# Moving layer 1's first adaLN weight group from before layer 0's routing to behind layer 0's last expert weight

### Which function is being tuned?

```python
def ada_mod(cvec, w, b):
    m = jax.nn.silu(cvec) @ w + b              # w: (1024, 6 * 1024) per layer
    return m.reshape(cvec.shape[0], 6, D_MODEL)

for i in range(DEPTH):
    mod = ada_mod(c, w_ada[i], b_ada[i])
    h = modulate(rmsnorm(x, norm_mix[i]), mod[:, 0], mod[:, 1])
    y = mixer(h)                               # by layer: pooling, mLSTM, attention, pooling
    x = x + mod[:, None, 2] * y
    h = modulate(rmsnorm(x, norm_ffn[i]), mod[:, 3], mod[:, 4])
    x = x + mod[:, None, 5] * moe(h, ...)      # router; up to 16 experts of 1024x256, 1024x256, 256x1024
```

### What was edited?

Group 3 leaves the list of groups that stand ahead of layer 0's experts. Its eight units are appended behind the last expert unit of layer 0, and the hold (on the first mLSTM unit) moves eight places on. On TensorE unit 0 is used before the last round's hidden transpose, unit 1 before its down projection, units 2 to 7 between that and the combine, and the transpose of the group's rows after the combine. The row copy on ScalarE stands ahead of the scaling of gathered rows, the addition on VectorE behind the residual. Bank 7, in which the group accumulates, becomes the last bank that the combine uses in layer 0.

```diff
         ADA_MIXER = [(), (4, 5, 6), (8, 9, 10), ()]
-        ADA_WINDOW = [(3,), (7,), (11,), ()]
+        ADA_TAIL = [(3,), (), (), ()]
+        ADA_WINDOW = [(), (7,), (11,), ()]
...
-            hold[len(units) + 3 * (NE - 1)] = (yg_in[NT - 1], 32 * (L + 1))
+            hold[len(units) + 3 * (NE - 1) + KC * len(ADA_TAIL[L])] = (yg_in[NT - 1], 32 * (L + 1))
...
             assert len(units) == moe_first[L] + 3 * (NE - 1)
+            ada_units(*ADA_TAIL[L])
...
-        COMBINE = [6, 2, 3, 1, 0, 7, 4, 5]
+        COMBINE = [[6, 7, 3, 1, 0, 2, 4, 5] if g else [6, 2, 3, 1, 0, 7, 4, 5] for g in ADA_TAIL]
...
-                    for c in (1, 2, 3, 0, 4, 5, 6, 7):
+                    for c in (2, 3, 0, 4, 5, 6, 7, 1) if ADA_TAIL[L] else (1, 2, 3, 0, 4, 5, 6, 7):
                         if c == 0:
                             pe.wait_ge(yb_ready, R + ROUNDS)
+                        if c == 1:
+                            for g in ADA_TAIL[L]:
+                                pe.wait_ge(mrow_ready, g + 1)
...
                 gates_ups(ROUNDS - 1)
+                state["u"] += 3 * (NE - 1)
+                for g in ADA_TAIL[L]:
+                    ada(g, 0)
                 turn_hidden(ROUNDS - 1)
+                for g in ADA_TAIL[L]:
+                    ada(g, 1)
                 down(ROUNDS - 1)
-                state["u"] += 3 * (NE - 1)
+                for g in ADA_TAIL[L]:
+                    ada(g, 2, 3, 4, 5, 6, 7)
                 combine()
+                for g in ADA_TAIL[L]:
+                    pe.wait_ge(x_ready, 8 * (n + 1) + 2)
+                    ada_columns(g)
...
                 out(ROUNDS - 1)
+                for g in ADA_TAIL[L]:
+                    mod_rows(g)
                 for t in range(NT):
                     scale(t)
...
                     ins.then_inc(x_ready, 1)
+                for w in ADA_TAIL[L]:
+                    mod_columns(w)
```

More of the change, by code:

```diff
@@ L1005, in combine @@
                 def combine():
-                    bank = [ps[c] for c in COMBINE]
+                    bank = [ps[c] for c in COMBINE[L]]
                     pe.wait_ge(ys_ready, 5 * L + 1)
                     pe.wait_ge(ya_ready, R + ROUNDS)
-                    for c in (1, 2, 3, 0, 4, 5, 6, 7):
+                    for c in (2, 3, 0, 4, 5, 6, 7, 1) if ADA_TAIL[L] else (1, 2, 3, 0, 4, 5, 6, 7):
                         if c == 0:
                             pe.wait_ge(yb_ready, R + ROUNDS)
+                        if c == 1:
+                            for g in ADA_TAIL[L]:
+                                pe.wait_ge(mrow_ready, g + 1)
                         mm(bank[c][:, 0:TOK], ysb[:, (ROUNDS - 1) % 2, c * P:(c + 1) * P], last_a, True, False)
```

### What does the profiler show before the change?

How to read it: one execution, slowest core, us unless ns; L and a number is a source line. 1 busy time by engine, 2 the same in 40 slices (tenths; PEclk the granted TensorE clock), 3 DMA queues, 4 the chain that set the end, 5 groups by cost and what they waited for, 6 DMA issues and landing times.

```text
span 1322.7 us, 24788 instructions
## 1 busy us (share of the span) xinstructions
PE 1200.5 (91%) x10404; PEld 697.5 (53%) x10404; DVE 383.4 (29%) x1218; ACT 316.7 (24%) x716; POOL 122.6 (9%) x188
## 2 busy tenths in 40 slices
PE   4788998789998899899978999999999997789996
PEld 2446544447885554654447643445465444565544
DVE  1345111340004522621132023341451115561113
ACT  1240111231124522211133211230411114401113
POOL 2000100210000000111020000000002111001101
PEclk9898999889999999899989999999999998989998
DMA  9999999794326873898979223891689987658993
GB/s 349 412 421 421 409 413 421 282 350 151 119 96 247 298 314 140 321 409 347 412 271 351 69 96 106 357 363 64 251 344 357 419 359 277 273 214 355 397 390 136
DMA packets 89708, 389.57 MB, mean 295 GB/s; under 512 B 10456, under 2 KB 38604, under 8 KB 53240
## 3 DMA queue, kind: packets, MB, share of 16 engines
q1 hardware_dynamic: 71568, 336.61, 65.2%
q0 software_dynamic: 17456, 51.07, 10.5%
q10 hardware_dynamic: 568, 0.23, 0.1%
HBM read 370.96 MB, written 27.96 MB: 302 GB/s over the span
## 4 chain that ended last, share of the span: by engine, by line
PE 76%; DMA 10%; DVE 5%; SPq 3%; issue 3%; ACT 2%; POOL 1%; POOLq 0%; DVEq 0%; ACTq 0%
PE bank L491 70%; DMA sb_ring<-in_w_ada 3%; PE bank L966 3%; SPq L449 2%; DMA slot_out<-sb_arena,sb_homes 2%; DMA sb_arena<-slot_out,sb_slots 2%; DMA sb_ring<-in_w_exp_up 2%; POOL sb_arena L2132 1%; DVE sb_xT L1994 1%; PE bank L984 1%; DMA slot_out<-sb_arena 1%; DMA sb_arena<-token_rows,sb_rows 1%; PE bank L894 0%; DVE sb_arena L1954 0%; PE bank L1017 0%
## 5 line engine op out<-in xcount | busy, mean ns | idle before, releaser
L491 PE MATMUL bank<-sb_ring,sb_arena 128*32 128x256 f32 (+1 forms) x6112 | 449.9, 429 | 17.3 <-DMA sb_ring<-in_w_exp_down 8.0
L491 PEld LDWEIGHTS bank<-sb_ring,sb_arena 128*32 128x32 f32 x6112 | 212.5, 111 | 197.8 <-issue 108.0
L491 PE MATMUL bank<-sb_arena 128*128 128x128 f32 (+11 forms) x776 | 140.7, 361 | 10.9 <-DVE sb_arena L1840 7.0
L491 PE MATMUL bank<-sb_ring,sb_hT 128*128 128x256 f32 x624 | 140.8, 387 | 6.2 <-ACT sb_hT L1225 6.2
L491 PEld LDWEIGHTS bank<-sb_ring,sb_hT 128*128 128x128 f32 x624 | 120.6, 194 | 26.9 <-issue 9.1
L491 PEld LDWEIGHTS bank<-sb_arena 128*128 128x128 f32 (+2 forms) x776 | 102.7, 194 | 45.6 <-issue 13.0
L491 PE MATMUL bank<-sb_ring,sb_cond 128*2 128x512 f32 x768 | 94.9, 616 | 8.8 <-DMA sb_ring<-in_w_ada 8.5
L491 PE MATMUL bank<-sb_arena,sb_ring 128*128 128x384 f32 (+2 forms) x288 | 95.5, 507 | 3.0 <-DVE sb_arena L1710 2.1
L1941 DVE TENSOR_TENSOR sb_arena<-sb_arena,bank 128x256 f32<-128x256 f32 x40 | 16.8, 421 | 248.9 <-PE bank L491 248.9
L491 PE MATMUL bank<-sb_hT,sb_ring 128*128 128x384 f32 x256 | 85.8, 498 | 2.6 <-ACT sb_hT L1225 2.6
L491 PEld LDWEIGHTS bank<-sb_arena,sb_ring 128*128 128x128 f32 (+1 forms) x288 | 49.9, 181 | 44.9 <-issue 19.0
(11 more groups left out here) (318 smaller groups left out, 1013.8 us busy)
## 6 DMA issues: line engine op xcount, KB each, us to landing
sb_ring<-in_w_ada SPq DMA_DIRECT2D x96, 1024.0 KB, 8.7
sb_ring<-in_w_exp_gate SPq DMA_DIRECT2D x60, 1024.0 KB, 10.4
sb_ring<-in_w_exp_up SPq DMA_DIRECT2D x60, 1024.0 KB, 12.7
sb_ring<-in_w_exp_down SPq DMA_DIRECT2D x60, 1024.0 KB, 15.1
sb_ring<-in_w_mlstm_in SPq DMA_DIRECT2D x12, 1024.0 KB, 12.1
token_rows<-sb_arena POOLq DMA_DIRECT2D x12, 512.0 KB, 7.6
slot_out<-sb_arena POOLq DMA_DIRECT2D x9, 512.0 KB, 8.8
sb_scratch<-in_w_exp_gate SPq DMA_DIRECT2D x4, 1024.0 KB, 9.0
```

The lines of the kernel that those rows point to most:

```text
L491: return pe.matmul(out, lhsT, rhs, start=first, stop=last)
```

### What were the times without the change?

| what | value |
|---|---|
| median of three runs | 1325.13 us |
| the profiled execution's own time; its span | 1324.39 us; 1322.7 us |
| TensorE matmul busy | 1200.5 us (91%) |
| VectorE, ScalarE, GpSimd busy | 383.4, 316.7, 122.6 us |
| DMA | 389.57 MB, mean 295 GB/s |
| mean granted TensorE clock | 0.962 |
| chain that ended last | PE 76%, DMA 10%, DVE 5%, SyncE's queue 3% |

### Faster or slower?

The edit cost 1.6% of the run time.

The changed kernel takes 1345.02 us (median of four runs, 1342.92 to 1349.49), beside 1323.97 us for the kernel before (four runs): a ratio of 1.0158, 95% interval 1.0135 to 1.018, or 21 us more. The profiled execution took 1346.72 us, its span is 1345.0 us. The forecast was 1333 us with a range of 1323 to 1341: the right direction, less than half of the size, and the measured time lies outside the range.

The account below looks back on a forecast made before the run. The prediction took DMA, saturated at about 420 GB/s, as the bound: 20 us of late transfers less 7 of lead and 6 of free DMA, plus 3 exposed, less 1, is 9 us, giving 1333 us, range 1323 to 1341.

Parts of the forecast that it names:

- a ring of twelve slots: Ahead of layer 0's experts: the first twelve expert units fill the ring; the thirteenth waits until TensorE has used the first.
- idle DMA in the first rounds: Layer 0's first expert rounds: 13 of the 20 us taken out ahead of the routing turn into idle DMA.
- the loss at the combine: End of layer 0: the group's matmuls now precede the combine's first 5.43 us, exposing 2 to 4 us.
- 20 us of late transfers: End of layer 0: the moved group's eight 1 MB units, about 2.5 us each, come back there.
- The lead of 7 us: From routing through layer 0's experts: about 7 us of the 20 removed survive as an earlier end of expert weights.
- The free DMA at the end: Between 233 and 256 us: 26% of 23 us of DMA is free, 6 us, hiding part of the group.
- The exposed work: End of layer 0: TensorE work exposed if the group's last unit lands with the gather, 2 to 4 us, summed as 3.
- The 1 us ahead of the first round: Ahead of layer 0's first expert round: the slot the group's matmuls leave saves 1 us.
- The way to the other side: Layer 0: early lead kept whole, last round and gather 8 us earlier, group hidden: 1318 us; faster by over 0.5%: 0.12.

### Why was the prediction wrong in size?

The main cause: the change moves 8.39 MB of weights (the group), 20 us of transfers at 420 GB/s, from a place where they cost nothing measurable to one where at most some 8 us of free DMA hide them. With the group's bytes cut to an eighth at the new place the kernel took 1327.5 us instead of 1345; with the same cut at the old place it took 1321.8 us beside 1322.5. So the bytes were worth nothing measurable where they stood and about 17 us where they were put (16 us by the traces of layer 0).

The prediction's direction held, and most of its mechanism: a ring of twelve slots that cannot prefetch beyond what TensorE has released, idle DMA in the first rounds (8.05 MB, 19 us at 420 GB/s, where it expected 13), the loss at the combine. Its sum was 20 us of late transfers less 7 us of surviving lead less 6 us of free DMA at the end, plus 3 us of exposed TensorE work less 1 us: 9 us. Term by term:

**The lead of 7 us: this step failed.** The prediction took eight units issued from 177 us on, worth 22 us, saw the last land at 205.85 and read the rest, 6 us, as a queue carried along from earlier, which would shrink with the bytes taken out ahead. But the queue had run low before that. The kernel before, in stretches of 2 us:

```profile
162.00:164.00 2.00, 2.00 (x44) 1.17 (x36) 0.00 (x0) 0.00 (x0) 1.29 (x2) 1.00 0.91 326
164.00:166.00 2.00, 2.00 (x44) 1.21 (x40) 0.00 (x0) 0.38 (x1) 0.33 (x1) 1.00 0.95 360
166.00:168.00 2.00, 2.00 (x44) 1.23 (x40) 0.00 (x0) 0.00 (x0) 0.00 (x0) 1.00 0.94 356
168.00:170.00 2.00, 2.00 (x28) 1.12 (x24) 0.85 (x2) 0.60 (x1) 0.00 (x0) 1.00 1.03 424
```

From 162 to 168 us the rate falls to 326 to 360 GB/s. SyncE's queue shows why: of the two issues in the first line below one went out at 150.79 and the other, which waited 9.9 us for TensorE to release its slot, at 161.16.

```profile
150.79 10.71 SPq L449 DMA_DIRECT2D sb_ring<-in_w_exp_down  x2
...
163.94 1.51 SPq L449 DMA_DIRECT2D sb_ring<-in_w_exp_up  x2
```

Whatever lead there was ends here. The weights queued at 177 us were units issued between 161 and 165.5 us, as TensorE released their slots, and then SyncE waited again until 177.13: taking bytes out ahead of the routing could not shorten that queue. The average over 122 to 178 us, 410 GB/s, had hidden that dip. In the changed kernel the same matmuls of the eighth round waited for their gate weights until 200.27 us, before until 200.06; the last round's matmuls on the up weights started at 236.43 beside 236.18. The lead measured 0, not 7 us.

**The free DMA at the end: right in its number, in part by luck.** 20 us of transfers less 6 us of free DMA is 14 us; the gather of the expert rows and the group ended 14.7 us after the gather of before (270.6 beside 255.9). But the 6 us were read from the DMA share (0.74 from 233 to 256); by the bytes, 272 of 420 GB/s, 8 us were free. And the transfers of the changed kernel did not end at full rate:

```profile
266.00:268.00 2.00, 1.59 (x8) 0.11 (x8) 0.00 (x0) 0.00 (x0) 0.00 (x0) 0.50 0.52 213
268.00:270.00 2.00, 0.30 (x4) 0.00 (x0) 0.00 (x0) 0.00 (x0) 0.00 (x0) 0.50 0.15 61
```

The 0.55 MB of these 4 us are worth 1.3 us at 420 GB/s, so the tail made up for about the two us that the share had hidden. No run shows why the last transfers thin out.

**The exposed work: 6 us, not 3.** From the gather's landing to the residual it was 2.1 us before (255.96 to 258.08); from the landing of group and gather it is 7.9 us after (270.64 to 278.55). TensorE's 6.22 us of combine matmuls ran behind the last unit. Before, the same matmuls took 5.43 us; in the changed kernel TensorE mostly waited for the group's units, was busy for 1.3 of the 4 us from 256 to 260, and from there to 272 us its granted clock was 0.50, the 1.2 GHz level. And on ScalarE the group's row copy stood ahead of the scaling of gathered rows, which so started at 272.6 instead of as rows landed (250.33 before):

```profile
272.10 0.60 ACT L1204 ACTIVATE sb_mrow<-bank 128x512 f32<-128x512 f32 x1 [20.02 <-PE bank L493]
272.60 3.40 ACT L1422 ACTIVATE sb_arena<-sb_arena 128x1024 f32<-128x1024 f32 x4
```

With most of the combine put ahead of the group's late units, the scaling ahead of the row copy and the loads left late, layer 1 started 3.6 us earlier.

**The 1 us ahead of the first round: not settled, and without effect.** The prediction took off 1 us for the group's matmuls that leave the time ahead of the first round. In the changed kernel the granted clock from 88 to 112 us was 0.69 instead of 0.86, and the first round began at 113.42 instead of 111.89 us; with an eighth of the bytes, but the same work there, the clock was 0.79 and the round began at 111.04. The second round of the changed kernel began 1.4 us earlier all the same (122.38 beside 123.76), as it no longer waited for its tokens; the wait for weights at 200 us took that back.

With the measured terms the sum is 14.7 + 5.8 = 20.5 us, what the residual's start shows, and the time rose by 21. The way to the other side that the prediction named, a lead kept whole and the group hidden behind it, did not happen. Two other explanations fell by runs: with the gather alone on the queues and the group behind it the kernel took 1353 us, so the sharing is not the cost, and with the engine order undone in part it still took 1336.9 us, so the order is the smaller part.

### What carries over to other kernels?

A transfer that fills time in which the ring would be full anyway can cost next to nothing, as the 8.39 MB did here. Before moving one out of a saturated stretch, look for the next stretch of a few us in which the rate dips because the issuer waits for slots: here no lead survived that point. Judge this in stretches shorter than a round, not by an average over many. And where a stage ends with a store, a gather and a combine, count the free bytes of the DMA there (here 8 us of 23 by the GB/s, 6 by the share) before putting a load into it, and put the work that needs no late load ahead of the work that does.

### What did the runs show of the hardware?

The DMA share can read full at a fraction of the rate. In the changed kernel:

```profile
118.00:120.00 2.00, 2.00 (x44) 1.23 (x40) 1.69 (x7) 0.00 (x0) 0.00 (x0) 1.00 0.99 199
```

Here 0.36 of the 0.40 MB moved belong to the queue of the indirect gathers. The engines count as 0.99 busy at 199 GB/s, while a stretch of mostly 1 MB weight loads moves 420 GB/s at a share of 1.01; so the missing bytes had to be added up from the GB/s column.

An indirect gather beside a stream of 1 MB loads from another queue took a median of 15.9 us to land instead of 5.8, and both ended between 270 and 271 us. By the Trainium skill, DMA: Bandwidth & Descriptors, Queues, rings and completion order, each DMA engine takes turns between the queues that have work, packet by packet; the trace agrees that neither goes first, with these numbers.
